# Expert products from split parts, with the tokens stationary

## What was changed

Up, gate and down products become sums of three products of split parts. The tokens are now stationary, and gate and up weights move, 512 columns at a time; so the inner values come out with tokens on the partitions and are transposed (`turn_hidden`) before `down`. ScalarE rounds weights, tokens and inner values; VectorE computes the remainders, those of the weights in place over the loaded weights. `down` of a block is issued after `up` of the next block. The first and the last pair of blocks are taken out of the hardware loops. A few semaphores elsewhere are merged (loads of x, the resuming of engines in layer 1). The transposes of the tokens, the gather, the store and the weights loaded are as before. Cut to its core:

```diff
+        w13_parts = [(view(mid_r, s * 4096, 4096), view(ring_r, (1 - s) * 6144, 4096)) for s in range(2)]
+        w2_parts = [(view(ysT_r, s * 2048, 2048), view(ring_r, (1 - s) * 6144 + 4096, 2048)) for s in range(2)]
-        xgT = view(r1, 2 * D, 2 * D, a=2)
+        xg_parts = [(view(r1_r, (2 + s) * D, D), view(hT_r, s * D, D)) for s in range(2)]
+        hid_parts = [(view(hT_r, 2 * D + s * FF, FF), view(hT_r, 2 * D + (2 + s) * FF, FF)) for s in range(2)]
...
 # SyncE
+                def load_pair(b):
+                    load_up(b + 2, 0)
+                    load_down(b + 1, 1)
+                    load_up(b + 3, 1)
+                    load_down(b + 2, 0)
...
 # ScalarE
+                def round_up(s, rnd):
+                    for i, signal in enumerate((gate_in, up_in)):
+                        act.wait_ge(signal[s], rnd * 16 + 16)
+                        nc.scalar.copy(w13_parts[s][0][:, i * 2048:(i + 1) * 2048], w13[s][:, i * 2048:(i + 1) * 2048]).then_inc(rounded, 1)
+                def round_down(s, rnd):
+                    act.wait_ge(down_in[s], rnd * 16 + 16)
+                    nc.scalar.copy(w2_parts[s][0], w2s[s]).then_inc(rounded, 1)
...
+                def block_rounds(b, s, rnd, first, last):
+                    gate_values(b, s)
+                    if not (last and s):
+                        round_tokens(b + 1, 1 - s)
+                    round_down(s, rnd)
+                    round_hidden(b, s)
+                    if not (first and s == 0):
+                        store_block(b - 1, 1 - s, rnd - 1 + s)
+                    if not last:
+                        round_up(s, rnd + 1)
...
 # VectorE
+                def remainder_up(s, count):
+                    for i in range(2):
+                        own = slice(i * 2048, (i + 1) * 2048)
+                        dve.wait_ge(rounded, count + i)
+                        V.tensor_tensor(w13_parts[s][1][:, own], w13[s][:, own], w13_parts[s][0][:, own], ALU.subtract).then_inc(w13_ready, 1)
...
+                def block_remainders(b, s, last):
+                    hidden(b, s)
+                    if not (last and s):
+                        remainder_tokens(1 - s, b * 5 + 6)
+                    remainder_down(s, b * 5 + (4 if last and s else 7))
+                    remainder_hidden(s, b * 5 + (5 if last and s else 8))
+                    if not last:
+                        remainder_up(s, b * 5 + 9)
...
 # TensorE
-                    for j in range(2 * FT):
-                        w = w13[s][:, (j // FT) * 2048:(j // FT + 1) * 2048].rearrange("p (k f) -> p k f", k=KD)
-                        for k in range(KD):
-                            last = mm(pair[1][:, s * 512 + j * P:s * 512 + (j + 1) * P],
-                                      w[:, k, (j % FT) * P:(j % FT + 1) * P], xgT[:, s, k * P:(k + 1) * P],
-                                      k == 0, k == KD - 1)
+                    w = [x.rearrange("p (j k f) -> p k j f", j=2, k=KD) for x in w13_parts[s]]
+                    for k in range(KD):
+                        last = three_products(pair[1][:, s * 512:(s + 1) * 512], [x[:, k * P:(k + 1) * P] for x in xg_parts[s]],
+                                              [x[:, k] for x in w], k == 0, k == KD - 1)
                     last.then_inc(h_filled, 1)
...
+                def turn_hidden(b, s):
+                    pe.wait_ge(hid_ready, b + 1)
+                    for k in range(FT):
+                        last = nc.tensor.transpose(pair[1][:, s * 512 + k * P:s * 512 + (k + 1) * P], hid[:, s, k * P:(k + 1) * P], ident)
+                    last.then_inc(hid_turned, 1)
...
                     for j in range(2):
                         for k in range(FT):
-                            last = mm(out[:, j * 512:(j + 1) * 512], hid[:, s, k * P:(k + 1) * P],
-                                      w2s[s][:, k * D + j * 512:k * D + (j + 1) * 512], k == 0, k == FT - 1)
+                            last = three_products(out[:, j * 512:(j + 1) * 512], [x[:, k * P:(k + 1) * P] for x in hid_parts[s]],
+                                                  [x[:, k * D + j * 512:k * D + (j + 1) * 512] for x in w2_parts[s]], k == 0, k == FT - 1)
...
+                def block(b, s, rnd, first, last):
+                    up(b, s)
+                    if not (last and s):
+                        gathered(b + 1, 1 - s, rnd + s)
+                    if not (first and s == 0):
+                        down(b - 1, 1 - s)
+                    turn_hidden(b, s)
```

More of the change, by code:

```diff
@@ L398, in bass_hybrid_step @@
         blk_ids = ids[:, 16:16 + NB]
-        pair_count = ids[:, 16 + NB:17 + NB]
+        pair_count, pairs_more = ids[:, 16 + NB:17 + NB], ids[:, 17 + NB:18 + NB]
         src_id = [ids[:, 60:61], ids[:, 61:62]]
@@ L418, in bass_hybrid_step @@
         consts_in, cv_in, cv_ready, sel_ready = (ctx.enter_context(nc.semaphore(n)) for n in ("consts_in", "cv_in", "cv_ready", "sel_ready"))
-        x_loaded = [ctx.enter_context(nc.semaphore(f"x_loaded{t}")) for t in range(TT)]
+        x_loaded = [ctx.enter_context(nc.semaphore(f"x_loaded{i}")) for i in range(2)]
         x_stored = [ctx.enter_context(nc.semaphore(f"x_stored{i}")) for i in range(2)]
@@ L425, in bass_hybrid_step @@
         layer_done = ctx.enter_context(nc.semaphore("layer_done"))
-        go = {e: ctx.enter_context(nc.semaphore("go_" + e)) for e in ("pe", "act", "dve", "pool")}
+        resumed = ctx.enter_context(nc.semaphore("resumed"))
         SIGNALS = ("x_squared", "x_root", "unit_ready", "scale_ready", "h_ready", "h_high_ready", "h_parts_ready",
@@ L448, in bass_hybrid_step @@
         pooled, pool_step, kpe_copied = (sem(n) for n in ("pooled", "pool_step", "kpe_copied"))
-        dve_step, act_step = sem("dve_step"), sem("act_step")
+        dve_step = sem("dve_step")
         g_high_ready, g_parts_ready = sem("g_high_ready"), sem("g_parts_ready")
@@ L466, in bass_hybrid_step @@
         picked = [sem(f"picked{i}") for i in range(TT)]
+        gate_in = [sem(f"gate_in{i}") for i in range(2)]
         up_in = [sem(f"up_in{i}") for i in range(2)]
+        rounded, w13_ready, w2_ready = sem("rounded"), sem("w13_ready"), sem("w2_ready")
+        hid_turned, down_ready = sem("hid_turned"), sem("down_ready")
         down_in = [sem(f"down_in{i}") for i in range(2)]
@@ L578, in _ @@
                     for t in range(TT):
-                        sp.dma_start(xt[:, t, :], x0[t * P:(t + 1) * P, :]).then_inc(x_loaded[t], 16)
+                        sp.dma_start(xt[:, t, :], x0[t * P:(t + 1) * P, :]).then_inc(x_loaded[min(t, 1)], 16)
                 sp.dma_start(pro_w[i], w_mod[0, :, j * 512:(j + 1) * 512].rearrange("(k p) n -> p k n", p=P)).then_inc(pro_in[i], 16)
@@ L696, in _ @@
                     sp.sem_clear(layer_done)
-                    for e in ("pe", "act", "dve", "pool"):
-                        sp.sem_inc(go[e], 1)
+                    sp.sem_inc(resumed, 1)
                 for key, _, _, _ in now[0].chunks[3:]:
@@ L734, in _ @@
                 sp.wait_ge(blocks_ready, 1)
-                n_pairs = sp.value_load(pair_count[0:1], min_val=1, max_val=NB // 2)
+                n_more = sp.value_load(pairs_more[0:1], min_val=1, max_val=NB // 2 - 2)
                 await_job(sp, ("mod", N_OWN - 1 if last_layer(L) else NMOD - 2))
[L737 to L748, removed]
@@ new lines, in expert_of, with load_up @@
+                def expert_of(b):
+                    return sp.value_load(blk_ids[0:1, ds(b, 1)], min_val=0, max_val=NE - 1)
+                def load_up(b, s):
+                    e = expert_of(b)
+                    sp.wait_ge(h_filled, b + 1)
+                    for w, at_, signal in ((w_gate, 0, gate_in), (w_up, 2048, up_in)):
+                        sp.dma_start(w13[s][:, at_:at_ + 2048].rearrange("p (k f) -> p k f", k=KD),
+                                     w[ds(L * NE + e, 1)].rearrange("a (k p) f -> p (a k) f", p=P)).then_inc(signal[s], 16)
@@ new lines, in load_down @@
+                def load_down(b, s):
+                    e = expert_of(b)
+                    sp.wait_ge(y_filled, b + 1)
+                    sp.dma_start(w2s[s].rearrange("p (k f) -> p k f", k=FT),
+                                 w_down[ds(L * NE + e, 1)].rearrange("a (k p) f -> p (a k) f", p=P)).then_inc(down_in[s], 16)
+                load_up(0, 0)
+                await_job(sp, ("mod", mods_of(L) - 1))
+                load_up(1, 1)
+                load_down(0, 0)
+                def load_pair(b):
[3 more added lines that the diff above has]
+                    load_down(b + 2, 0)
@@ L749, in _ @@
+                with sp.Fori(0, n_more) as it:
+                    load_pair(it * 2)
+                load_pair(n_more * 2)
+                load_down(n_more * 2 + 3, 1)
                 if not last_layer(L):
-                    sp.wait_ge(h_filled, n_pairs * 2 + 2)
+                    sp.wait_ge(h_filled, n_more * 2 + 6)
             store_x()
@@ L796, in _ @@
```

(145 more changed lines are left out.)

## The program it belongs to

```python
hid = jax.nn.silu(jnp.einsum('nd,edf->nef', x, w1)) * jnp.einsum('nd,edf->nef', x, w3)   # d = 1024, f = 256
out = jnp.einsum('nef,efd->nd', hid * gates[:, :, None], w2)
```

## Baseline

| | |
|---|---|
| time, median of 3 runs | 2114.25 us (2105.11 to 2116.78) |
| the profiled execution: time, span | 2111.91 us, 2110.1 us |
| TensorE matmul, VectorE, ScalarE busy | 1917.5 us (91%), 787.5 us (37%), 579.1 us (27%) |
| mean granted TensorE clock | 0.947 of full |
| gate, up, down weights, each per block | 1024 KB; 7.0, 12.2, 10.7 us from issue to landing (median) |
| output of a block stored | 512 KB, 7.3 us |
| chain that ended last | TensorE 82%, VectorE 11%, ScalarE 3%, DMA 2% |

### One profiled run, no edit

The page is one execution under the profiler, slowest core; times in us unless marked ns, Lnnn a source line. Parts: engine busy times, 40 slices in busy tenths (PEclk is TensorE's granted clock), DMA queues, the critical chain, the costliest instruction groups (busy, mean ns, idle before and its releaser), DMA issues.

```text
span 2110.1 us, 30232 instructions
## 1 busy us (share of the span) xinstructions
PE 1917.5 (91%) x12620; PEld 1607.4 (76%) x12620; DVE 787.5 (37%) x1415; ACT 579.1 (27%) x920; POOL 166.0 (8%) x192
## 2 busy tenths in 40 slices
PE   7899989999999996999959998989999999959992
PEld 3899555679999983878748985557799998747881
DVE  2221575762323445111162225477523234431114
ACT  2310261662112321111142203516522123201112
POOL 0100610000000000010040033100000000001001
PEclk8799999999999998999968999999999999969996
DMA  9113161322213418999772133031111324269994
GB/s 355 51 63 83 61 232 41 114 68 61 80 61 100 169 68 315 351 351 363 280 266 91 38 77 133 13 108 61 61 61 60 100 80 170 90 224 356 355 338 169
DMA packets 191349, 322.97 MB, mean 153 GB/s; under 512 B 9672, under 2 KB 121608, under 8 KB 190984
## 3 DMA queue, kind: packets, MB, share of 16 engines
q1 hardware_dynamic: 171176, 262.05, 36.1%
q10 hardware_dynamic: 12288, 31.02, 4.2%
q0 software_dynamic: 7776, 28.32, 3.8%
HBM read 291.64 MB, written 38.11 MB: 156 GB/s over the span
## 4 chain that ended last, share of the span: by engine, by line
PE 82%; DVE 11%; ACT 3%; issue 2%; DMA 2%; POOL 0%; POOLq 0%; SPq 0%; DVEq 0%; ACTq 0%
PE pair L1731 72%; PE opair L1731 6%; PE pair L1803 3%; DVE mid L1280 1%; PE pair L1744 1%; DMA r<-h_rows,ids 1%; DVE r L1569 1%; ACT r L1047 1%; DMA ysT<-expert_out,ids 1%; ACT r L1011 1%; DVE mid L1292 1%; DMA ring<-in_w_mod 0%; DVE hT L1433 0%; DVE mid L1321 0%; DVE r L1150 0%
## 5 line engine op out<-in xcount | busy, mean ns | idle before, releaser
L1731 PEld LDWEIGHTS pair<-r,ring 128*128 128x128 f32 x2176 | 252.1, 194 | 18.8 <-issue 15.3
L1731 PE MATMUL pair<-r,ring 128*128 128x128 f32 x2176 | 252.6, 278 | 2.6 <-DVE r L1565 2.6
L1731 PE MATMUL pair<-hT_r,mid_r 128*128 128x320 f32 x768 | 237.3, 309 | 0.0
L1731 PE MATMUL pair<-r_r,ring_r 128*128 128x320 f32 x832 | 211.8, 309 | 2.7 <-DVE ring_r L1165 2.7
L1731 PE MATMUL pair<-ysT_r,mid_r 128*128 128x256 f32 (+1 forms) x768 | 171.2, 314 | 12.5 <-issue 7.4
L1731 PE MATMUL pair<-mid_r 128*128 128x320 f32 x576 | 178.9, 311 | 1.6 <-issue 1.6
L1731 PE MATMUL pair<-r_r,mid_r 128*128 128x256 f32 (+2 forms) x576 | 179.7, 312 | 0.0
L1731 PE MATMUL pair<-mid_r,ring_r 128*128 128x320 f32 x576 | 178.0, 309 | 0.0
L1731 PEld LDWEIGHTS pair<-r_r,ring_r 128*128 128x128 f32 x832 | 145.8, 188 | 3.3 <-DVE ring_r L1165 3.3
L1731 PEld LDWEIGHTS pair<-hT_r,mid_r 128*128 128x128 f32 x768 | 144.2, 188 | 0.5 <-issue 0.5
L1731 PEld LDWEIGHTS pair<-ysT_r,mid_r 128*128 128x128 f32 x768 | 132.5, 195 | 12.9 <-issue 7.5
(11 more groups left out here) (257 smaller groups left out, 3241.1 us busy)
## 6 DMA issues: line engine op xcount, KB each, us to landing
ring<-in_w_mod SPq DMA_DIRECT2D x23, 2048.0 KB, 9.0
ring<-in_w_gate SPq DMA_DIRECT2D x34, 1024.0 KB, 7.0
ring<-in_w_up SPq DMA_DIRECT2D x34, 1024.0 KB, 12.2
ring<-in_w_down SPq DMA_DIRECT2D x34, 1024.0 KB, 10.7
ring<-in_w_in SPq DMA_DIRECT2D x24, 1024.0 KB, 7.2
expert_out<-r ACTq DMA_DIRECT2D x34, 512.0 KB, 7.3
ring<-in_w_in SPq DMA_DIRECT2D x8, 2048.0 KB, 10.3
ring<-in_w_branch SPq DMA_DIRECT2D x12, 1024.0 KB, 5.1
```

The source lines that it names most:

```text
L1731: return nc.tensor.matmul(out, lhsT, rhs, start=first, stop=last, skip_group_check=True)
```

## Measured

The edit cost 0.79% of the run time.

The changed kernel takes 2130.11 us (median of 7 runs, 2121.11 to 2134.88 us) where the kernel before takes 2114.25 us: a ratio of 1.0079, 95% interval 1.0064 to 1.0094. It is slower by 0.8%. The forecast was 2103 us, and the time lies inside the range, on the other side of no change.

The account below looks back on a forecast made before the run. The prediction took the expert blocks to be bound by weight transfers, 11.6 us each instead of 11.8; 2114 - 5 (blocks) - 6 (layer starts and ends) = 2103 us, range 2070 to 2145.

Parts of the forecast that it names:

- -5 us for the blocks: Expert stage: 30 of 34 blocks take 11.6 us instead of 11.8, saving 5 us.
- -6 us for the starts and ends of the layers: First and last blocks of each layer, weights already there: perhaps 3 us per layer saved, entered as -6 us.
- TensorE needs 9.5 us per block: Expert blocks: 24 up products 5.4 us, 12 down products 2.7 us, with ten transposes of 0.13 us: 9.5 us.
- Both fit in 11.8 us: Expert blocks: added rounding on ScalarE, some 9.5 us, and remainders on VectorE, 9 us, each fit in the 11.8 us transfer time.
- The silu wait hides behind the late down: Expert blocks: TensorE's silu wait of about 0.85 us is covered by the down product issued late.
- Paced by the transfers, 11.6 us: Expert blocks: bytes unchanged, 4.19 MB at 356 GB/s, so transfers set the pace at 11.6 us instead of 11.8.
- 3 us per layer from the first and last blocks: First and last blocks of each layer, weights already there: perhaps 3 us gained per layer, net of the longer start.
- The way to the other side: Experts: late weight delays silu, token parts, buffers; transfers pause, TensorE loses clock; 13.0 us per block, 2155 us; slower chance 0.26.

## Review

### Why the prediction was wrong

**Main cause.** The blocks got longer because a slot now needs longer from one request for its weights to the next. The weights of a slot are asked for when the up product that reads them is done, and the next up product on that slot starts when they have landed, have been rounded and have a remainder. That turn sets the pace of two blocks: 10.2 us landing, 1.9 us rounding, 3.8 us on VectorE (remainder 2.3 us, then the inner values and token remainder that stood behind it), 7.4 us up product and 0.8 us of issue and gaps, in all 24.1 us in a turn of the faster of two profiles and 25.9 us in one of the other, where two blocks took 23.55 us before. Two measurements show it. With the up weights neither rounded nor split in layer 1, but transferred in full, the steady block there fell from 12.3 to 10.8 us and the kernel took 2115.2 us (the changed kernel beside it 2138.0 us). With filler products that keep TensorE busy in its gap, its clock went back to 1.00, the up product from 7.4 to 5.8 us, the block to 11.6 us and the kernel to 2120.4 us. The first measurement brought the clock back to 1.00 as well, so the two gains overlap. The sum had -5 us for the blocks and -6 us for the starts and ends of the layers; in the two profiles the blocks cost 7.7 and 19.9 us more than before, the starts and ends 5.3 and 7.9 us more.

**"TensorE needs 9.5 us per block": right at full clock, mis-sized without it.** 5.4 us was forecast for the up product. In a slow block of the changed kernel it took 7.4 us, in another profile 8.6 us, and 5.8 us with the gap filled. The rows gave 0.23 us for each product at full clock, and that holds, as do 9.3 us for the fast blocks; after the gap of a slow block products come at 0.43 us, at 1.2 GHz, for some 3 of the 7.4 us. The Trainium skill describes this in "TensorE: Matmul & The Clock Gate", section "HAM oscillation — how this bites in real kernels": a wait for a transfer in each tile leaves the next tile to start at half clock. The trace agrees in the clock: a gap of 2.5 us before the turning of the inner values and 0.8 us behind it, a granted clock of 0.50 in part of the next up product, and 0.90 to 0.93 in the stage where it was 1.00. Here, though, the gap ends on VectorE, which stood behind the late weights, and the half clock sets in only some 1.1 us into that product.

**"Both fit in 11.8 us": this is the step that failed.** ScalarE's 9.5 us (8.5 in the trace) and VectorE's 9 us of work per block were added up and compared with the block, as if they had nothing to do with when the weights may be asked for. They do fit: with an eighth of the up transfer and all the engines' work in place a block took 10.2 to 10.3 us. But 4.2 us of that work, and the inner values and token remainder behind it, stand in series between a landing and the product that frees the buffer, and there are only two buffers: this is what makes the turn of 24.1 us.

**"The silu wait hides behind the late down": no, in every second block.** The silu could have run at about 1961.5 us of the trace and started at 1964.85, behind the rounding of a late weight. Turning the order round, with silu and token parts first, made it worse: 2170.1 us, 13.4 us per block, since rounding, remainder and up product were then in series in every block. So the order of the queue is the better of the two that were tried; whether a third would help is open.

**"Paced by the transfers, 11.6 us": the transfers could go faster, and did not set the pace.** 356 GB/s was read as what the DMA can do, because its share was 1.01 beside a full TensorE. With the up weights unsplit the same bytes went at 381 to 382 GB/s, 10.8 us per block. The Trainium skill says in "Perfetto Trace Analysis", section "Engine Utilization", that 358 GB/s is a core's share of the memory with its neighbour active, and that a single core can go above it, up to some 435 GB/s by its 16 DMA engines. These runs agree that 356 was not the top. Before the change the transfers went at TensorE's pace: it was busy 49.7 of 50 us, and no transfer stood in the chain of waits of those blocks. The 11.6 us of the run with filler products equal the forecast only in the number: there they are half a turn of a slot, 23.1 us.

**"3 us per layer from the first and last blocks": the sign was wrong.** In the first profile the start cost 2.3 us per layer more, as the first up product now waits for rounded weights and a token remainder (it begins 16.5 us after its up weights were asked for, 11.8 us before), and the end gave nothing (29.35 against 29.24 us from the last issue of gate weights to the last store).

**What held.** The way to the other side was named as it came: late weights that hold up silu and token parts, buffers freed late, transfers that pause, a TensorE that loses its clock. It was priced at 13.0 us per block and 2155 us; 11.8 to 12.6 us per block were measured, and 2130 us. It got a chance of only 0.26; the sum was made from totals per engine, in which a turn of a slot does not appear.

### What to carry to other kernels

Work that is put between a landing and the product that frees the buffer belongs to the buffer's turn, however idle the engine that does it: add up landing, preparation and product for one slot and compare that with the number of slots times the block, before comparing any engine's total. A full share of the DMA beside a full TensorE does not say which of the two sets the pace; see whether any wait ends on a transfer. When TensorE is relieved, ask where its idle time will fall, and leave room in the range for a lost clock: here 24 products took 5.7 us at full clock and 7.1 to 8.6 us where part of them ran at half clock.

### What was not expected of the hardware

The DMA's busy share was 1.01 at 356 GB/s in the kernel before, and 1.06 at 382 GB/s with the up weights unsplit, so a share of 1.0 did not mean a full DMA here. Filler products that nobody reads shortened the kernel: 12 products of 512 columns in every second block took the time from 2130.1 to 2120.4 us.
